# A routed-expert layer: tokens gathered from the split residual and scaled afterwards, gathering mixed with the first gate products, and another order of the last down projection

## The edit

- The rows are gathered from the residual `h` itself, split into `rh` and `rl` quarter by quarter behind the output projection. The normalised rows are no longer made. The gain of the norm (`g2x`) is applied where a gathered block leaves PSUM. The factor 1/rms of each row (`rscale`) comes from two more small matmuls per expert and one more VectorE copy, and enters at the SiLU and at the product of gate and up.
- In the routing, the softmaxes are no longer awaited: the top experts are taken from the logits, and the probabilities are used only in the tail. The ranks use fp32r. The table of row numbers (`rowid`) is made before the ranks; constants come from GpSimd.
- The first `lo` unit of the experts is moved behind the routing. Gathering is cut into four parts over five banks, and the gate products of expert 0 stand between them.
- In each expert step the slot table is copied after the first `lo` unit and not after the ninth.
- The tail: `hi` and `lo` of the last down projection stand ahead of the sums of expert 30; the result sums wait for each bank's own matmul; the rows are read on two queues (SyncE's and ScalarE's).

```diff
@@ -549,18 +563,16 @@
                         load_first(i, r)
                     steps_and_last(r)
...
                     cols = slice(s * D // 2, (s + 1) * D // 2)
-                    for k in range(2):
-                        sp.dma_start(yk[:, t, k, cols], rows[:, t, k, cols]).then_inc(yk_in[2 * t + s], 16)
+                    sp.dma_start(yk[:, t, 0, cols], token_rows[:, t, 0, cols]).then_inc(yk_in[2 * t + s], 16)
...
@@ -822,53 +844,58 @@
                     for k in range(4, 8):
                         gla_mix_hi(k)
+            def rows_hi(n):
+                act.wait_ge(resid_ready, n + 1)
+                for t in range(TT):
+                    act.copy(rh[:, t, 512 * n:512 * (n + 1)], resid[:, t, 512 * n:512 * (n + 1)]).then_inc(rh_ready, 1)
...
-            def resid_t(n):
-                for i in (2 * n, 2 * n + 1):
-                    act.wait_ge(u2_t, i + 1)
-                    act.copy(u2t[:, 2 * i:2 * i + 2, :].rearrange("p k l -> p (k l)"),
-                             bank[4 + i % 2][:, :]).then_inc(u2t_a, 1)
+            def resid_t(i):
+                act.wait_ge(u2_t, i + 1)
+                if i >= 4:
+                    act.wait_ge(logit_parts, i // 2 - 1)
+                k = 2 * i % (KD // 2)
+                act.copy(u2t[:, k:k + 2, :].rearrange("p k l -> p (k l)"), bank[4 + i % 2][:, :]).then_inc(u2t_a, 1)
...
                 if (c - U_OUT) % 4 == 0 and c - U_OUT >= 8:
-                    resid_t((c - U_OUT) // 4 - 2)
-            resid_t(D // 512 - 2)
+                    resid_t((c - U_OUT) // 2 - 4)
+                    resid_t((c - U_OUT) // 2 - 3)
+            resid_t(4)
+            resid_t(5)
+            hi_unit(act, U_EXP)
+            rows_hi(D // 512 - 1)
+            resid_t(6)
             squares(D // 512 - 1)
             root(5, stat2[:, 0:TT], stat[:, 0:TT])
-            resid_t(D // 512 - 1)
-            hi_unit(act, U_EXP)
             hi_unit(act, U_EXP + 1)
...
+            def gathered_out(k):
                 act.wait_ge(xall_mm, k + 1)
-                ins = act.copy(xall[:, k, 0:2 * SEQ], bank[2 + k % 4][:, :])
-                ins.then_inc(xall_a, 1)
+                act.activation(xall[:, k, 0:2 * SEQ], gather_bank(k)[:, :], ACT.Copy,
+                               scale=g2x[:, k:k + 1]).then_inc(xall_a, 1)
...
+                act.wait_ge(rscale_ready, n + r + 1)
+                act.activation(gate_sb[:, :], gate_sb[:, :], ACT.Silu, scale=rscale[:, 0:1]).then_inc(silu_e, 1)
...
+            def first_rows_hi(q, r):
+                ks = slice(4 * q, 4 * q + 4)
+                (expert_rows_hi(SLOTS * r, ks)).then_inc(xs0_hi, 1)
+            for q in range(4):
+                gathered_out(4 * q)
+                gathered_out(4 * q + 2)
+                act.wait_ge(xall_d, 2 * q + 2)
+                act.wait_ge(xall_a, 2 * q + 2)
+                first_rows_hi(q, 0)
+                if q in (1, 2):
+                    hi_of(act, first_unit(1 + q, 0))
             act.wait_ge(routed, 1)
...
-                for q in range(SPLIT_DOWN):
-                    hi_of(act, last_unit(q, r))
                 result_lo(n - 1)
...
+            act.wait_ge(scattered, 16 * E * n_rounds)
+            for t in range(TT):
+                for s in range(2):
+                    cols = slice(s * D // 2, (s + 1) * D // 2)
+                    act.dma_start(yk[:, t, 1, cols], token_rows[:, t, 1, cols]).then_inc(yk_in[2 * t + s], 16)
...
+            def rows_lo(n):
+                for t in range(TT):
+                    dve.wait_ge(rh_ready, TT * n + t + 1)
+                    dve.tensor_tensor(rl[:, t, 512 * n:512 * (n + 1)], resid[:, t, 512 * n:512 * (n + 1)],
+                                      rh[:, t, 512 * n:512 * (n + 1)].bitcast(F32), ALU.subtract).then_inc(rl_ready, 1)
...
             residual(D // 512 - 1)
-            dve.wait_ge(quarters_sq, D // 512)
+            dve.wait_ge(u2_t, 8)
+            dve.wait_ge(logit_parts, 2)
+            dve.tensor_copy(u2t[:, 6:8, :].rearrange("p k l -> p (k l)"), bank[5][:, :]).then_inc(u2t_d, 1)
...
@@ -1400,7 +1458,9 @@
                 dve.tensor_tensor(up_sb[:, :], bank[1][0:SLOTS, :], up_sb[:, :], ALU.add).then_inc(up_ready, 1)
                 dve.wait_ge(silu_e, n + 1)
                 dve.wait_ge(up_ready, n + 1)
-                dve.tensor_tensor(up_sb[:, :], gate_sb[:, :], up_sb[:, :], ALU.mult).then_inc(h_ready, 1)
+                dve.wait_ge(rscale_ready, n + r + 1)
+                dve.scalar_tensor_tensor(out=up_sb[:, :], in0=up_sb[:, :], scalar=rscale[:, 0:1], in1=gate_sb[:, :],
+                                         op0=ALU.mult, op1=ALU.mult).then_inc(h_ready, 1)
...
-                dve.wait_ge(native_used, 2 * n + 2)
                 for q in range(4):
+                    if q < 3:
+                        dve.wait_ge(columns_done, 3 * n + q + 1)
+                    else:
+                        dve.wait_ge(native_used, 2 * n + 2)
                     dve.wait_ge(y_lo_out, 4 * n + q + 1)
                     dve.tensor_tensor(yrow[:, 512 * q:512 * (q + 1)], bank[2 + q][0:SLOTS, :],
                                       ylo[:, 512 * q:512 * (q + 1)], ALU.add).then_inc(y_ready, 1)
             def slots_rows(n, e):
                 dve.wait_ge(idn_mm, n + 1)
+                dve.tensor_copy(rscale[:, :], bank[7][0:SLOTS, 1:2]).then_inc(rscale_ready, 1)
                 dve.tensor_tensor(idn[:, bass.ds(e, 1)], bank[7][0:SLOTS, 0:1], empty[0:SLOTS, :],
                                   ALU.add).then_inc(idn_ready, 1)
+            def first_rows_lo(q, r):
+                dve.wait_ge(xs0_hi, 4 * r + q + 1)
+                expert_rows_lo(SLOTS * r, slice(4 * q, 4 * q + 4)).then_inc(xs0_ready, 1)
+            def gathered_out(k):
+                dve.wait_ge(xall_mm, k + 1)
+                dve.tensor_scalar(xall[:, k, 0:2 * SEQ], gather_bank(k)[:, :], g2x[:, k:k + 1], None,
+                                  ALU.mult).then_inc(xall_d, 1)
             n_rounds = dve.value_load(nrounds[0:1, 0:1], min_val=1, max_val=SEQ // SLOTS)
+            lo_unit(dve, U_EXP)
             picked(0)
-            for n in range(D // 512):
-                normed_lo(n)
             lo_unit(dve, U_EXP + 1)
-            for t in range(TT):
-                for k in range(2):
-                    own(dve.tensor_scalar(esum[:, 20 + 2 * t + k:21 + 2 * t + k], rowno[:, :],
-                                          float(k * SEQ + t * P) - BIG, None, ALU.add))
-                own(dve.tensor_scalar(rt["t32"][:, t, :], rt["m1"][:, t, :], esum[:, 21 + 2 * t:22 + 2 * t], None, ALU.mult))
-                own(dve.scalar_tensor_tensor(out=rowid[:, t, 0:E], in0=rt["m0"][:, t, :],
-                                             scalar=esum[:, 20 + 2 * t:21 + 2 * t], in1=rt["t32"][:, t, :],
-                                             op0=ALU.mult, op1=ALU.add))
-            dve.memset(empty[:, :], BIG).then_inc(rows_ready, 1)
-            dve.wait_ge(rows_ready, 1)
-            for k in range(1, KD, 2):
-                dve.wait_ge(xall_mm, k + 1)
-                dve.tensor_copy(xall[:, k, 0:2 * SEQ], bank[2 + k % 4][:, :]).then_inc(xall_d, 1)
+            for q in range(4):
+                gathered_out(4 * q + 1)
+                gathered_out(4 * q + 3)
+                first_rows_lo(q, 0)
+                if q in (1, 2):
+                    lo_of(dve, first_unit(1 + q, 0))
...
-                for q in range(4):
-                    dve.wait_ge(xs0_hi, 4 * r + q + 1)
-                    expert_rows_lo(SLOTS * r, slice(4 * q, 4 * q + 4)).then_inc(xs0_ready, 1)
-                for i in range(2, 8):
+                    for q in range(4):
+                        first_rows_lo(q, r)
+                    lo_of(dve, first_unit(2, r))
+                    lo_of(dve, first_unit(3, r))
+                for i in range(4, 8):
                     lo_of(dve, first_unit(i, r))
-                    if i == 5:
-                        slots_rows(E * r, 0)
+                    if i == 4:
+                        slots_rows((E + 1) * r, 0)
                         picked(1)
                     if i == 6:
                         gate_sum(E * r)
@@ -1464,26 +1530,29 @@
                     hidden(n - 1)
                     for j in range(8 + SPLIT_DOWN):
                         lo_of(dve, step_unit(j, n))
+                        if j == 0:
+                            dve.wait_ge(h_ready, n)
+                            slots_rows(n + r, e)
+                            picked(e + 1)
                         if j == 1 and later:
                             result(n - 2)
                         if j == 4:
                             hidden_lo(n - 1)
                         if j == 5:
                             gate_sum(n)
-                        if j == 8:
-                            slots_rows(n, e)
-                            picked(e + 1)
                 step(1, False)
                 with dve.Fori(2, E) as e:
```

(204 more changed lines are left out.)

122 lines of the change are left out of this document (50 added, 72 removed).

## The computation

```python
def _rmsnorm(x, g):
    xf = x.astype(jnp.float32)
    y = xf * lax.rsqrt(jnp.mean(xf * xf, axis=-1, keepdims=True) + EPS)
    return (y * g.astype(jnp.float32)).astype(x.dtype)

def hier_moe(u, w_rg, b_rg, w_re, b_re, w_g, w_u, w_d):      # 4 groups of 8 experts, hidden width 512
    ...
    p_group = jax.nn.softmax((xt @ w_rg).astype(f32) + b_rg.astype(f32), axis=-1)
    g_idx = jnp.argmax(p_group, axis=-1)
    p_g = jnp.max(p_group, axis=-1)
    ...
    p_e = jax.nn.softmax(e_logits, axis=-1)
    top_v, top_i = lax.top_k(p_e, TOP_K)                       # TOP_K = 2
    ...
    for g in range(N_GROUPS):
        hg = jax.nn.silu(jnp.einsum('nd,edf->nef', xt, w_g[g])) * jnp.einsum('nd,edf->nef', xt, w_u[g])
        y = y + jnp.einsum('nef,efd->nd', hg * combine[:, g, :, None].astype(hg.dtype), w_d[g])

    h = h + mix @ w_out[l]
    u2 = _rmsnorm(h, norm2_g[l])
    h = h + hier_moe(u2, w_router_group[l], b_router_group[l], w_router_expert[l], b_router_expert[l],
                     w_exp_gate[l], w_exp_up[l], w_exp_down[l])
    out = _rmsnorm(h, norm_f_g)[:, N_META:]
```

## Baseline

| what | value |
|---|---|
| median of 3 runs | 1586.04 us |
| profiled execution, own time / span | 1588.13 / 1586.4 us |
| busy: PE / DVE / ACT / POOL | 92% / 77% / 65% / 19% |
| VectorE `lo` of the expert units (L415) | 636 of 128x1024, mean 1206 ns |
| ScalarE `hi` of the expert units (L409) | 636 of 128x1024, mean 1047 ns |
| DMA, all bytes | 487.88 MB, mean 308 GB/s |

### Profiler output for the unedited kernel

One profiled execution on the slowest core, in us unless ns is written; L12 is line 12 of the kernel. 1 busy time (PEld: TensorE's weight loads), 2 busy tenths in 40 slices (PEclk: granted clock), 3 DMA queues, 4 the chain that ended last, 5 costly groups with the idle time before them and its releaser, 6 DMA issues.

```text
span 1586.4 us, 22785 instructions
## 1 busy us (share of the span) xinstructions
PE 1455.1 (92%) x6798; PEld 1007.0 (63%) x6798; DVE 1222.8 (77%) x1542; ACT 1024.4 (65%) x1336; POOL 305.7 (19%) x106
## 2 busy tenths in 40 slices
PE   6999999999995889999999999999999999999981
PEld 4999999989884655555555555555555555555550
DVE  4664455655546689989998999899989998998974
ACT  4554434435444577878787878778777878787852
POOL 3000000000000003222422232223223322323230
PEclk9999999999996999999999999999999999999996
DMA  9854555636651389999999999999999999999964
GB/s 214 217 150 129 133 139 155 160 107 213 211 184 55 146 341 404 406 406 395 406 403 412 399 409 406 407 397 401 409 412 402 400 413 408 400 404 408 393 287 160
DMA packets 172797, 487.88 MB, mean 308 GB/s; under 512 B 14080, under 2 KB 112432, under 8 KB 122304
## 3 DMA queue, kind: packets, MB, share of 16 engines
q1 hardware_dynamic: 169120, 478.52, 79.9%
q0 software_dynamic: 3632, 8.76, 1.9%
HBM read 480.94 MB, written 18.87 MB: 315 GB/s over the span
## 4 chain that ended last, share of the span: by engine, by line
PE 69%; DVE 17%; issue 11%; DMA 1%; DVEq 1%; ACT 0%; SPq 0%; ACTq 0%; POOLq 0%
PE bank L1835 14%; DVE lo L415 11%; PE bank L1814 10%; PE bank L1815 8%; PE bank L1550 6%; PE bank L1552 6%; PE bank L1551 6%; DVE yrow L1417 3%; PE bank L1825 3%; PE bank L1853 2%; PE bank L1826 2%; PE bank L1760 2%; PE bank L1758 2%; PE bank L1759 2%; PE bank L1803 1%
## 5 line engine op out<-in xcount | busy, mean ns | idle before, releaser
L415 DVE TENSOR_TENSOR lo<-raw,hi 128x1024 fp32r<-128x1024 f32 x636 | 733.4, 1206 | 3.8 <-ACT hi L409 3.3
L409 ACT CAST hi<-raw 128x1024 fp32r<-128x1024 f32 x636 | 631.5, 1047 | 92.0 <-PE bank L1815 86.0
L1814 PE MATMUL bank<-hi,xs 128*128 128x512 f32 x1024 | 437.5, 427 | 48.7 <-DVE lo L415 45.3
L1815 PE MATMUL bank<-lo,xs 128*128 128x512 f32 x1024 | 406.9, 397 | 0.0
L1814 PEld LDWEIGHTS bank<-hi,xs 128*128 128x128 f32 x1024 | 193.4, 189 | 188.4 <-DVE lo L415 147.7
L374 DVE TENSOR_TENSOR lo<-raw,hi 128x1024 fp32r<-128x1024 f32 x134 | 163.2, 1224 | 191.1 <-ACT hi L366 190.7
L644 POOL DMA_INDIRECT expert_rows<-yrow,idx x32 | 206.4, 6449 | 523.5 <-DVE yrow L1417 507.6
L366 ACT CAST hi<-raw 128x1024 fp32r<-128x1024 f32 x134 | 139.5, 1048 | 182.7 <-PE bank L1552 140.9
L1550 PE MATMUL bank<-uh,hi 128*128 128x272 f32 (+1 forms) x784 | 227.6, 290 | 2.9 <-DVE lo L374 2.9
L1835 PE MATMUL bank<-raw,hf 128*64 128x512 f32 x512 | 226.6, 595 | 0.0
L1551 PE MATMUL bank<-ul,hi 128*128 128x272 f32 (+1 forms) x784 | 224.4, 286 | 0.0
(11 more groups left out here) (304 smaller groups left out, 1243.2 us busy)
## 6 DMA issues: line engine op xcount, KB each, us to landing
raw<-in_w_exp_gate_dram SPq DMA_DIRECT2D x128, 1024.0 KB, 7.9
raw<-in_w_exp_up_dram SPq DMA_DIRECT2D x128, 1024.0 KB, 6.8
raw<-in_w_exp_down_dram SPq DMA_DIRECT2D x128, 1024.0 KB, 7.9
raw<-in_w_in_dram SPq DMA_DIRECT2D x48, 1024.0 KB, 6.0
raw<-in_w_out_dram SPq DMA_DIRECT2D x16, 1024.0 KB, 5.0
yk<-expert_rows SPq DMA_DIRECT2D x8, 512.0 KB, 8.0
resid<-in_x_dram SPq DMA_DIRECT2D x1, 2048.0 KB, 9.1
resid<-in_x_dram POOLq DMA_DIRECT2D x1, 2048.0 KB, 10.7
```

The costliest lines, as they stand in the source:

```text
L409: act.copy(hi[(u.h0 + s) % SPLIT][:, :], raw[u.slot][:, s * HALF:(s + 1) * HALF]).then_inc(hi_ready, 1)
L415: dve.tensor_tensor(lo[(u.h0 + s) % SPLIT][:, :], raw[u.slot][:, s * HALF:(s + 1) * HALF], hi[(u.h0 + s) % SPLIT][:, :].bitcast(F32), ALU. ...
L1814: pe.matmul(bank[b][:, :], x, part(hi[g], i % 2, 512), start=(q == 0 and i == 0), stop=False)
L1815: ins = pe.matmul(bank[b][:, :], x, part(lo[g], i % 2, 512), start=False, stop=(q == 3 and i == 3))
```

## Timing with the edit

Run time went up by 2.5%.

The changed kernel took 1628.8 us (median of 4 runs, 1621.23 to 1630.33), against 1586.39 us before (median of 4 runs): ratio 1.025, 95% interval 1.0217 to 1.0283. It is slower by 42 us, where 18 us less were forecast.

The account below looks back on a forecast made before the run. The prediction took the loop as bound by VectorE's chain (368 of 400 us busy), with the clock at 1.00. Routing, loop and tail summed as 17.5 - 4 + 4.6 = 18 us less, 1568 us, between 1560 and 1578.

Parts of the forecast that it names:

- Routing and gathering: From logits to first expert rows: shorter VectorE/TensorE chain and gate units between gathering parts gain 18.3 us, 17.5 net.
- 0.8 us had been taken off: In the gathering: deduction from 18.3 us because VectorE does two weight units before emptying the first gathered bank.
- The loop: Expert steps: a small copy (about 0.07 us) and three-operand product add 0.13 us each, 4 us lost over 31.
- The other side: Loop and gathering: VectorE's chain 0.6 us longer a step, gathering stalls; 8 us gained against 18 lost, 1592 us.
- The tail: After the loop: earlier last down projection 1.5 us, earlier result sums 1.6, rows on two queues 1.5; 4.6 us gained.

## Review

### Why the prediction was wrong

**The cause of the measured loss.** In an expert step VectorE now copies the slot table, the row factor and the next pick (0.45 us) after its first weight unit, ahead of the fifth weight half. With 0.25 us more in front of and in the scaled product, TensorE waits 1.79 us for that half and not 1.08 us. The granted clock of TensorE then falls from full to half in 19 of 30 steps, and these cost 46.0 us. With only this copy moved behind VectorE's fourth unit, the clock stayed at full in all 30 steps and the kernel took 1576.65 us, 0.71% less than the kernel before beside it (ratio 0.9929, interval 0.9905 to 0.9953), where the change as made took 1628.8 us. With a delay of 0.61 us put at the same place into the kernel before, and nothing else, the clock fell in 12 of 30 steps and it took 1633.06 us, against 1588.0 us beside it. With the same delay behind the fourth unit it took 1619.92 us: 22 steps kept a wait of about 1.1 us and the full clock, and in 8 the wait was 1.9 us for another reason, of which 5 lost the clock. That the length of this wait matters is shown; that the float32 products ahead of it matter too was not tried.

**Routing and gathering, 17.5 us forecast: close.** VectorE started on the first expert rows at 508.92 instead of 534.99 us, and the first float32 down product began 15.5 us earlier (569.90 instead of 585.45 us). The norm's products, the eight subtractions and the exponentials are gone from VectorE's chain. The two `lo` units ahead of the first emptied bank did hold up the gathering: TensorE waited 2.13 us for VectorE in it, where 0.8 us had been taken off.

**The loop, 0.13 us a step forecast: the step of the prediction that failed.** It had two faults. The small one is size: VectorE's chain grew by 0.32 us a step. The copy (0.06 us) and the wider product (0.05 us) were counted, but not 0.20 us more between the sum and this product, where the engine now waits for three events and not two; which of them takes the time was not tried. That costs 9.3 us and not 4. The large one is the clock. The prediction took the granted clock of 1.00 as given, since the kernel before held it through the whole loop. The profile before showed a kernel in which TensorE waits 1.08 us in each step at a fixed place, right behind 7 us of float32 products and four weight halves; the change put 0.70 us of VectorE's work in front of exactly this wait. The prediction added the copy to VectorE's total, and did not ask where in the step it stood. The place decides: with the table at the later place and the same total, the step was 31.77 us and never more.

**The other side.** The prediction did name a longer chain with added waits as the strongest way to a slower kernel, at 0.6 us a step and 1592 us. The direction was seen, the mechanism was not: in the profiled execution the mean step was 1.85 us longer (0.31 at full clock, and 46.0 / 30 = 1.53 from the half clock).

**The tail, 4.6 us forecast: about right.** It gained 6.7 us, from the start of the second last float32 down product to the end (50.7 against 57.4 us). Of these, 3.6 us lie in that step: the last down product began sooner and ran at full clock, where before its first part ran at half clock. In the kernel with the table copied later the clock was low there for 3.4 us, and the tail gained 4.8 us. The per-bank waits gave 1.8 us: VectorE finished 0.8 us and not 2.6 us behind the last matmul. Reading the rows on two queues gave about 1.3 us.

**Waits and the two clock levels.** The Trainium skill, page "TensorE: Matmul & The Clock Gate", section "A second HAM failure mode: psum-queue depth-cycling", says that short idles between groups of matmuls can make the clock swing between its two levels, so that throughput drops although each matmul at full clock has its usual time. By that rule a loop can lose its clock to waits that are short against its step; the trace agrees, with waits of 1.79 us in steps of 32 us, clock levels of 1.00 and about 0.5 (2.4 and 1.2 GHz), and a pitch of 0.23 us per matmul at full and 0.43 us at half clock. The waits of 1.08 us in the steps of the kernel before, of 31.45 us, did not cost it the clock, so the length decides too.

### What to carry to other kernels

A TensorE loop can be at full clock with little to spare. Before an instruction is moved or added on the engine that feeds TensorE, look in the timeline for the longest wait of TensorE in a step, and see whether the new work stands in front of it: the same 0.5 us cost 0.32 us a step in one place (with all else that the change adds) and 1.85 us in the other. If the granted clock of a stretch changes between two traces, read the length of TensorE's waits first, and try the suspected work at another place of the same step before giving up the rest of the change.

### What the runs showed of the hardware

Of the 150 expert steps counted in five kernels, the clock fell only in those with a wait of 1.69 us or more (36 of 68) and in none of the 82 with at most 1.37 us. It stayed low for 3.4, 6.8 or 10.2 us each time, although TensorE was busy in it (6.80 of 6.80 us in one such stretch).

With an added operation of VectorE (a record of 0.68 us, both inputs in SBUF) behind its fourth weight unit, 22 of GpSimd's 32 scatters took about 17.2 us and 8 about 1.0 us, where in the kernel before 30 of 32 took 6.5 to 6.7 us; GpSimd was busy for 168 us of 400 and not 120. With the same operation behind the first unit the scatters stayed at 6.7 us (102 us of 400). The Trainium skill, page "GPSIMD Engine Reference", section "8. Key points", says that GpSimd shares its SBUF interfaces with VectorE and that they contend when a VectorE instruction has two SBUF inputs. The scatters of 17.2 us fit that, but do not show it as the cause: VectorE's weight subtractions, which have two SBUF inputs as well, run beside the scatters of 6.7 us in the kernel before.
